# A norm merged with its gate in another order, rows loaded by tile, and squares taken beside a product, in a fused fp32 network on one core

**Profiler page.** One profiled execution on the slowest core, in us unless ns is written; L12 is line 12 of the kernel. 1 busy time (PEld: TensorE's weight loads), 2 busy tenths in 40 slices (PEclk: granted clock), 3 DMA queues, 4 the chain that ended last, 5 costly groups with the idle time before them and its releaser, 6 DMA issues. The chain is left out here.

```text
span 4026.0 us, 51060 instructions
## 1 busy us (share of the span) xinstructions
PE 3423.8 (85%) x21652; PEld 1984.5 (49%) x21652; DVE 1138.6 (28%) x2222; ACT 669.9 (17%) x1254; POOL 324.2 (8%) x463
## 2 busy tenths in 40 slices
PE   6999998999978899897699997897777899587766
PEld 3767476575523455677333332556666447332222
DVE  2314222323321166553200000244444225300000
ACT  1105012111120124331100000213121013100000
POOL 0000000000000000000111111124633000000000
PEclk9999999999989899898899999897787899799999
DMA  3210222424451200004799997311002110599999
GB/s 126 73 63 20 91 80 95 163 99 144 157 217 43 87 7 0 32 11 157 249 396 396 396 396 273 125 37 22 17 14 85 68 42 29 210 361 403 400 403 355
DMA packets 275894, 638.46 MB, mean 159 GB/s; under 512 B 64196, under 2 KB 126996, under 8 KB 268374
## 3 DMA queue, kind: packets, MB, share of 16 engines
q1 hardware_dynamic: 265622, 612.13, 40.8%
q0 software_dynamic: 10048, 23.07, 2.5%
HBM read 594.11 MB, written 41.05 MB: 158 GB/s over the span
## 5 line engine op out<-in xcount | busy, mean ns | idle before, releaser
L391 PE MATMUL bank<-weights_l,hT_l 128*128 128x256 f32 (+3 forms) x1552 | 476.7, 474 | 11.5 <-ACT values_l L321 4.4
L391 PEld LDWEIGHTS bank<-weights_l,hT_l 128*128 128x128 f32 (+1 forms) x1552 | 334.2, 221 | 151.8 <-issue 76.3
L1831 PE MATMUL bank<-expert_weights_l,expert_tokensT_l 128*32 128x512 f32 x3072 | 338.1, 596 | 11.9 <-DMA expert_weights_l<-in_moe_w 10.1
L2036 PE MATMUL bank<-expert_weights_l,expert_tokensT_l 128*64 128x512 f32 x1024 | 239.8, 615 | 82.7 <-DMA expert_weights_l<-in_moe_w 81.7
L386 PE MATMUL bank<-hT_l,weights_l 128*128 128x512 f32 (+1 forms) x832 | 286.4, 506 | 1.0 <-DVE padded_l L2882 1.0
L386 PEld LDWEIGHTS bank<-hT_l,weights_l 128*128 128x128 f32 x832 | 159.9, 193 | 125.3 <-issue 114.8
L1831 PEld LDWEIGHTS bank<-expert_weights_l,expert_tokensT_l 128*32 128x32 f32 x3072 | 107.5, 110 | 228.4 <-issue 227.6
L1705 POOL DMA_INDIRECT expert_rows_l<-normed_rows,row_numbers_l x16 | 15.4, 960 | 2359.0 <-DMA row_numbers_l<-selected_rows 2354.8
L1312 PE MATMUL bank<-hT_l,gate_weights_r 128*128 128x512 f32 x384 | 199.4, 647 | 5.2 <-ACT gate_rows_r L1319 4.6
L2036 PEld LDWEIGHTS bank<-expert_weights_l,expert_tokensT_l 128*64 128x64 f32 x1024 | 78.8, 140 | 233.1 <-issue 177.8
L1866 PE MATMUL bank<-expert_weights_l,rows 128*32 128x512 f32 x1536 | 167.9, 592 | 0.9 <-ACT rows L1906 0.9
(11 more groups left out here) (525 smaller groups left out, 4680.8 us busy)
## 6 DMA issues: line engine op xcount, KB each, us to landing
expert_weights_l<-in_moe_w SPq DMA_DIRECT2D x192, 2048.0 KB, 25.2
ada_weights_r<-in_ada_w SPq DMA_DIRECT2D x48, 1024.0 KB, 4.9
weights_l<-in_w_in SPq DMA_DIRECT2D x9, 2048.0 KB, 7.5
weights_l<-in_w_in SPq DMA_DIRECT2D x15, 1024.0 KB, 5.1
gate_weights_r<-in_w_in SPq DMA_DIRECT2D x24, 512.0 KB, 5.5
weights_l<-in_od_w_in SPq DMA_DIRECT2D x7, 1024.0 KB, 5.6
gate<-gate_rows_r SPq DMA_DIRECT2D x24, 256.0 KB, 5.4
weights_l<-in_ev_w_in SPq DMA_DIRECT2D x3, 2048.0 KB, 7.7
```

Source lines behind the costliest of these rows:

```text
L391: ins = pe.matmul(bank[r:r + x.shape[1], :n], x, w_sb[:, k, :n], start=k == 0, stop=k == kt - 1)
L1831: return pe.matmul(bank[q * STRIP:(q + 1) * STRIP, :], xs[:, k, e, g * STRIP:(g + 1) * STRIP], w[:, j, h * HALF:(h + 1) * HALF], start=k = ...
L2036: ins = pe.matmul(bank[h * S:h * S + S, :], rows(k), ring[r][:, k % DEEP, h * HALF:(h + 1) * HALF], start=k == 0, stop=k == KT - 1)
```

**Starting point.**

| what | value |
|---|---|
| median of 3 runs | 4031.4 us (4030.0 to 4039.46) |
| the profiled execution's own time, and its span | 4027.73 us, 4026.0 us |
| TensorE matmul, weight load | 3423.8 us (85%), 1984.5 us (49%) |
| VectorE, ScalarE, GpSimd | 1138.6 us (28%), 669.9 us (17%), 324.2 us (8%) |
| mean granted TensorE clock | 0.923 |
| HBM read, written | 594.11 MB, 41.05 MB |

**Task.**

```python
o_b = rms_norm(o_fwd + o_bwd, hg_norm_w[layer]) * jax.nn.silu(g_b.reshape(B, S, HG_HEADS, HG_DV))
y_b = jnp.einsum('bsc,cd->bsd', o_b.reshape(B, S, HG_WIDTH), w_proj_b[layer].astype(f32))
merged = jax.nn.sigmoid(zgate_a) * y_a + jax.nn.sigmoid(zgate_b) * y_b
h_res = h_res + jnp.einsum('bsd,de->bse', merged, w_out[layer].astype(f32))
...
y = xf * lax.rsqrt(jnp.mean(jnp.square(xf), -1, keepdims=True) + EPS)   # rms_norm_2, then * gain * (1 + scale) + shift
```

**Change tried.**

- The first gate passes SiLU as its tiles are evicted beside the recurrence; the whole-gate SiLU in the merge is gone.
- The sums of the heads' squares go into four column strips of TensorE, two heads to a strip, where one matmul per head wrote eight rows. Gain and gate are multiplied in by VectorE before and around the statistic; one multiplication per head stays behind the spread.
- The modulation rows and norm gains are loaded at the start of the merge, turned before the spread, and the scales are made between the two large products.
- The squares of X are taken tile by tile behind the last tiles of the `w_out` product, and in the odd layer as the tiles of X land; X is reloaded in six transfers with a signal each. The Square of the last tile is preceded by a Sqrt of one column (`root_table`), there and in `gated_output`.
- The gate rows of the later layers have a signal of their own.

```diff
@@ -1316,7 +1316,7 @@
         act.wait_ge(summed.sem, n + 1)
         if n:
             act.wait_ge(stored.sem, 16 * n)
-        act.copy(out[:, :], bank[:, :]).then_inc(copied.sem, copied.one())
+        act.activation(out[:, :], bank[:, :], ACT.Copy if j else ACT.Silu).then_inc(copied.sem, copied.one())
         sp.wait_ge(copied.sem, at + n + 1)
         sp.dma_start(kept[j][:, ct, :], out[:, :]).then_inc(stored.sem, stored.sixteen())
     sp.wait_ge(stored.sem, stored.n)
...
@@ -1376,19 +1376,23 @@
         gb, za, zb, ya, yb = (sb(name, [P, KT, SEQ]) for name in (
             "gateT", "attention_gateT", "recurrence_gateT", "attention_outT", "merged_outT"))
         w = sb("gain", [P, 1])
-        one_of = sb("one_column_of_ones", [P, 2 * HH - 1])
-        spread = sb("head_to_partitions", [HH, HH, P])
-        rstd = sb("one_by_root", [HH, SEQ])
-        gb_landed, zb_landed, za_landed, ya_landed, context_landed = (Signal(nc, f"{n}_landed") for n in (
-            "recurrent_gate", "recurrence_merge_gate", "attention_merge_gate", "attention_branch", "context_rows"))
+        STRIPS, STRIP = 4, P // 4
+        one_of = sb("columns_of_ones", [P, HH // STRIPS, STRIP])
+        spread = sb("head_to_partitions", [P, HH, P])
+        rstd = sb("one_by_root", [P, SEQ])
+        mod_rows, mod_gains = sb("mod_rows", [2 * 6 * KT, 2, P]), sb("norm_gains", [P, 2, 2, KT])
+        gb_landed, zb_landed, za_landed, ya_landed, context_landed, mod_landed = (Signal(nc, f"{n}_landed") for n in (
+            "recurrent_gate", "recurrence_merge_gate", "attention_merge_gate", "attention_branch", "context_rows",
+            "modulation_rows"))
         squared, summed, shifted, rooted, gated, opened = (Signal(nc, n) for n in (
-            "recurrence_squared", "heads_summed", "statistic_shifted", "statistic_rooted", "gate_ready",
+            "recurrence_squared", "heads_summed", "statistic_shifted", "statistic_rooted", "outputs_gated",
             "merge_gate_ready"))
-        load_columns(core, w[:, :], I["hg_norm_w"], 0, 1)
         width = core.ring[0].shape[2]
         slot = core.chunk % 2
         early = []
         sp.dma_start(gb[:, :, :], gates[0]).then_inc(gb_landed.sem, gb_landed.sixteen())
+        load_columns(core, w[:, :], I["hg_norm_w"], 0, 1, gb_landed)
+        modulation_loaded(core, I, mod_dram, mod_rows, mod_gains, mod_landed)
         for c in range(2):
             if c == 1:
                 for dst, src, signal in ((zb, gates[1], zb_landed), (za, gates[2], za_landed),
...
@@ -1405,40 +1409,53 @@
         core.settle(act)
         core.settle(dve)
         core.settle(pe)
-        dve.memset(one_of[:, :], 0.0).then_inc(core.link_v.sem, core.link_v.one())
+        dve.memset(one_of[:, :, :], 0.0).then_inc(core.link_v.sem, core.link_v.one())
         dve.wait_ge(core.link_v.sem, core.link_v.n)
-        dve.memset(one_of[:, HH - 1:HH], 1.0).then_inc(shifted.sem, shifted.one())
-        dve.tensor_copy(spread[:, :, :], bc(C["ident"][:HH, :HH], P)).then_inc(shifted.sem, shifted.one())
+        per = HH // STRIPS
+        for j in range(per):
+            dve.memset(one_of[:, j, j:j + 1], 1.0).then_inc(shifted.sem, shifted.one())
+            row = C["ident"][:, :].rearrange("p (s r) -> p s r", r=STRIP)[:, :, j]
+            dve.tensor_copy(spread[:, j * STRIPS:(j + 1) * STRIPS, :], bc(row, P)).then_inc(shifted.sem, shifted.one())
+        prepared = shifted.n
         half = HH // 2
         for a in range(0, HH, half):
             act.activation(sq[:, a:a + half, :], oT[:, a:a + half, :], ACT.Square).then_inc(squared.sem, squared.one())
         bank = core.bank[len(core.emptied_by) % len(core.bank)]
-        pe.wait_ge(shifted.sem, 2)
+        pe.wait_ge(shifted.sem, prepared)
         if len(core.emptied_by) >= len(core.bank):
             pe.wait_ge(*core.emptied_by[-len(core.bank)])
-        core.emptied_by.append((shifted.sem, 3))
-        for h in range(HH):
-            if h % half == 0:
-                pe.wait_ge(squared.sem, h // half + 1)
-            ins = pe.matmul(bank[:HH, :], one_of[:, HH - 1 - h:2 * HH - 1 - h], sq[:, h, :], start=h == 0, stop=h == HH - 1)
+        core.emptied_by.append((shifted.sem, prepared + 1))
+        for j in range(per):
+            pe.wait_ge(squared.sem, j + 1)
+            for q in range(STRIPS):
+                ins = pe.matmul(bank[q * STRIP:(q + 1) * STRIP, :], one_of[:, j, :], sq[:, j * STRIPS + q, :],
+                                start=j == 0, stop=j == per - 1)
         ins.then_inc(summed.sem, summed.one())
+        def gate_outputs(a, b):
+            for h in range(a, b):
+                dve.scalar_tensor_tensor(out=oT[:, h, :], in0=oT[:, h, :], scalar=w[:, 0:1], in1=gb[:, h, :],
+                                         op0=ALU.mult, op1=ALU.mult).then_inc(gated.sem, gated.one())
+        dve.wait_ge(gb_landed.sem, gb_landed.n)
+        dve.wait_ge(squared.sem, 1)
+        gate_outputs(0, half)
         dve.wait_ge(summed.sem, 1)
-        dve.tensor_scalar(rstd[:, :], bank[:HH, :], 1.0 / HDK, EPS, ALU.mult, ALU.add).then_inc(shifted.sem, shifted.one())
-        act.wait_ge(shifted.sem, 3)
+        dve.tensor_scalar(rstd[:, :], bank[:, :], 1.0 / HDK, EPS, ALU.mult, ALU.add).then_inc(shifted.sem, shifted.one())
+        act.wait_ge(shifted.sem, prepared + 1)
         act.activation(rstd[:, :], rstd[:, :], ACT.Sqrt).then_inc(rooted.sem, rooted.one())
-        act.wait_ge(gb_landed.sem, gb_landed.n)
-        act.activation(gb[:, :, :], gb[:, :, :], ACT.Silu).then_inc(gated.sem, gated.one())
+        dve.wait_ge(squared.sem, 2)
+        gate_outputs(half, half + 1)
         dve.wait_ge(rooted.sem, 1)
         dve.reciprocal(rstd[:, :], rstd[:, :]).then_inc(shifted.sem, shifted.one())
-        pe.wait_ge(shifted.sem, 4)
-        dve.wait_ge(landed.sem, landed.n)
+        gate_outputs(half + 1, HH)
+        modulation_turned(core, C, mod_rows, mod_landed)
+        pe.wait_ge(shifted.sem, prepared + 2)
         def take(e, h, bank):
-            linked(e, core.link_v, e.scalar_tensor_tensor(out=oT[:, h, :], in0=oT[:, h, :], scalar=w[:, 0:1],
-                                                          in1=bank[:, :], op0=ALU.mult, op1=ALU.mult))
             if h == 0:
-                e.wait_ge(gated.sem, 1)
-            return e.tensor_tensor(oT[:, h, :], oT[:, h, :], gb[:, h, :], ALU.mult)
+                e.wait_ge(gated.sem, gated.n)
+            return e.tensor_tensor(oT[:, h, :], oT[:, h, :], bank[:, :], ALU.mult)
         products(core, HH, lambda pe, h, bank: pe.matmul(bank[:, :], spread[:, h, :], rstd[:, :], start=True, stop=True),
                  take, ready=True)
...
@@ -1457,12 +1474,23 @@
             return e.tensor_tensor(here, here, ya[:, ct, t0:t0 + n], ALU.add)
         dense(core, oT, HH, SEQ, I["w_proj_b"], 0, D, take, transposed=True, who=lambda i: "v", early=early)
-        modulation_columns(core, I, C, mod_dram)
+        modulation_scales(core, C, mod_gains)
+        pe.wait_ge(core.emptied_v.sem, core.emptied_v.n)
+        rows_at = core.emptied_v.n
         dense(core, yb, KT, SEQ, I["w_out"], 0, D,
               lambda e, tt, col, n, ps: e.tensor_tensor(X[:, tt, col:col + n], X[:, tt, col:col + n],
-                                                        ps, ALU.add), who=lambda i: "v", ready=False)
-        for eng in (act, dve):
+                                                        ps, ALU.add), who=lambda i: "v", ready=True)
+        for eng in (act, dve, sp):
             eng.wait_ge(context_landed.sem, context_landed.n)
+        act.wait_ge(opened.sem, opened.n)
+        junk = sq[:, 0:2, :].rearrange("p a b -> p (a b)")
+        for t in [*range(NT, NX), *range(NT)]:
+            if t < NT:
+                act.wait_ge(core.emptied_v.sem, rows_at + (D // width - 1) * NT + t + 1)
+            if t == NT - 1:
+                root_table(core, C)
+            act.activation(junk, X[:, t], ACT.Square, accum_out=ss[:, t:t + 1]).then_inc(step.sem, step.one())
+            act.wait_ge(step.sem, step.n)
...
@@ -1541,28 +1569,45 @@
                         .then_inc(kept.sem, kept.sixteen())
             if i + 1 < blocks * KT:
                 load(i + 1)
-        sp.wait_ge(kept.sem, kept.n)
-def modulation_columns(core, I, C, mod_dram):
-    dve, step = core.nc.vector, core.step
+        for eng in (sp, dve, act):
+            eng.wait_ge(kept.sem, kept.n)
+def modulation_loaded(core, I, mod_dram, rows, g, signal):
+    for layer in range(2):
+        core.load(rows[:, layer, :], mod_dram[layer].rearrange("w (j p) -> (w j) p", p=P), signal)
+        for j, name in enumerate(("norm1_g_2", "norm2_g_2")):
+            load_columns(core, g[:, layer, j, :], I[name], layer * D, KT, signal)
+def modulation_turned(core, C, rows, signal):
+    core.nc.tensor.wait_ge(signal.sem, signal.n)
+    core.nc.vector.wait_ge(signal.sem, signal.n)
```

(75 more changed lines are left out.)

**Outcome.** New time over old: 0.9865, so faster.

| what | before | changed |
|---|---|---|
| median | 4033.16 us (4030.0 to 4039.46, 4 runs) | 3981.56 us (3976.14 to 3986.62, 4 runs) |
| the profiled execution's own time, and its span | 4027.73 us, 4026.0 us | 3977.95 us, 3976.2 us |
| TensorE matmul busy | 3423.8 us | 3400.1 us |
| mean granted TensorE clock | 0.923 | 0.93 |

The changed kernel takes 0.9865 of the time before (95% interval 0.9851 to 0.9878), 51.6 us less by the medians.

What follows compares the result with a forecast made beforehand. The order of short steps on different engines, not any engine's busy time, was taken to set the end; 15 + 7.2 + 7.2 + 2.6 + 3 - 4 = 31 us off gave 4000 us, range 3990 to 4013.

Steps and rivals of the forecast that it cites:

- the w_out product: Branch merge's second product: weights there in time once modulation rows load earlier, 12.3 us, plus 2.6 us at first sum; 15 us.
- The failed step: Sum of the terms, 31 us: holds no term for the gate rows' own signal at the two later attentions.
- squares and table loads: Even and odd layers' norms: five squares and a table load hidden, 7.2 us each; two loads behind gated outputs, 2.6 us.
- the SiLU evictions: Eight evictions beside the recurrence, a 1.28 us table load each and one back: 4 us charged of up to 20.5.
- The mis-sized step: Branch merge: strips cut the sums from 8.74 to about 3 us, but VectorE gates four heads first; 3 us gained.
- The way to a slower kernel: SiLU evictions: every table switch stops TensorE and its clock falls after each; about 4068 us, slower given 0.03.

**Why the prediction fell short: a wait that was not priced.**

**The main cause.** The change takes 51.6 us off (4033.2 to 3981.6 us) by ending or shortening idle time on TensorE in four kinds of place, and the largest single gain, just ahead of that at the w_out product, is one the prediction did not price: the wait of the two later attentions for gate rows that they do not use. The kernel with only the gate rows' signal put back took 3999.0 us, 17 us more than the changed kernel, and the kernel before with only that signal added took 4017.0 us, 18.7 us less than before (ratio 0.9939 to 0.9971). In the traces the idle time ahead of the latent attention's scores went from 7.6 to 1.1 us and the eight passes behind it from 5.5 to 2.8 us; at the neighbourhood attention it was 5.6 to 1.6 us and 3.3 to 1.9 us. The whole lead gained there is about 15 us.

**The failed step.** The prediction summed 15 us for the w_out product, 7.2 + 7.2 + 2.6 for squares and table loads, 3 for the merge, less 4 for the SiLU evictions, and had 31 us and 4000 us. It passed over the fifth part of the change, the separate signal for the gate rows, and so put it at nothing without a reason; the runs showed about 15 us by the traces and 17 to 19 us by the medians. An extra signal looks like tidying; it is the removal of a wait from every engine that settles on the common one. What waited last for it was to be read before: the first scores stand in the trace of the kernel before with 7.61 us idle behind a transfer of modulation rows.

**The mis-sized step.** For the branch merge ahead of its two large products the prediction counted 3 us, as the sum over the heads gets shorter but VectorE gates four heads first; the trace has 10.3 us from the last modulation sum (1146.28 before, 1148.29 after) to the first merged tile (1194.80 and 1186.54). By pieces: 2.4 us since ScalarE's squares no longer wait for the gain to land; 0.1 us from the squares to the statistic, because what the strips' shorter sum saves (3.6 us for 8.7 us) goes into waiting for gate rows and gating four heads; 5.2 us in the spread (15.45 to 10.25 us from its start to the next product), where VectorE has one operation per head and TensorE's granted clock comes back (0.75 over the product, for 0.51); and 2.6 us in the first tile behind it (10.04 to 7.46 us). Widening the contraction from 8 to 128 rows in the kernel before gave 2.8 of the last two. The other 5 us go with the second VectorE operation, by the traces: with 128 rows and two operations per head TensorE stood idle for 4.7 us before the next product and that product began at a clock of 0.82, with one operation it was 0.8 us and 1.00. That operation was not taken out alone.

**The w_out product: right.** The prediction had the weights there in time once the modulation rows are loaded earlier, worth 15 us; 14.6 us were found in the traces (71.8 to 57.2 us from the first merged tile to the first w_out sum), 12.4 us from the gap ahead of the product and 2.2 us from its first sum, which had come late behind that gap. With the modulation rows put back between the products, that stretch was 15.1 us longer and the kernel 10.6 us slower by the medians.

**The squares and table loads: the squares right, the table loads only in part.** 17 us was forecast, for squares taken early or by tile and a table load taken off the chain each time; the traces have 14.1 us. At the even layer's norm it was 5.9 us instead of 7.2: the table load is ordered behind the wait for the last row, so it changed places without leaving the chain. At the odd layer's norm, from the reload's request to one over the root, 19.5 us became 13.7 us, 5.8 us instead of 7.2: the first square started 6.7 us earlier, but the tiles landed about as fast as ScalarE squared them, so that from there on all six squares and the table load stood in its line. Behind the two gated outputs the table load is ordered ahead of the wait, and there the step from the last row to one over the root fell by 1.3 us (3.5 to 2.1 us) and by 1.1 us (3.7 to 2.7 us). With all of it put back the kernel took 3991.6 us, 10 us more. The Trainium skill, "ScalarE: Activation LUTs", section "What ACT_TABLE_LOAD costs", puts the load at about 1283 ns, as every load in these traces measures, and adds a drain of about 1380 ns for each switch. The traces show no such drain at these norms: ahead of the loads at the gated outputs ScalarE was idle for 0.02 us, the next activation starts 0.01 us behind the load, and taking a load off the chain there gave 1.3 and 1.1 us, not 2.7.

**The SiLU evictions: overpriced.** For eight tiles of the first gate that pass SiLU beside the recurrence the prediction charged 4 us, with up to 20.5 us possible. ScalarE made two table loads for the eight SiLU evictions and one more load at an exponential behind them, since copies in between needed none; TensorE's wait for them went from 4.6 to 4.7 us. By the Trainium skill, "ScalarE: Activation LUTs", section "Table sets: the hidden batching unit", cheap functions such as copy are in every set; the trace agrees, with no load at the sixteen plain evictions behind the last SiLU. The way to a slower kernel, a clock that fell at each switch, did not occur: the granted clock from 640 to 1150 us was 0.96 in both.

**What does not add up exactly.** The local gains are 10.3 + 14.6 + 5.9 + 5.8 + 2.4 us and about 15 us for the two waits, 54 us. Against the 31 us of the forecast that is 15 us more for the signal, 7.3 us for the merge and 4 us for the SiLU evictions, and 3.3 us less for the squares, the table loads and the w_out product. The profiled spans differ by 49.8 us. What is missing was lost in stretches that the change does not touch. The changed kernel's trace was 2.0 us behind when the merge began; another execution of it was 1.6 us ahead there, so this is no price of the SiLU evictions. Another 3.3 us went in the odd layer's inputs, in a product that contracts 8 rows (8.3 us instead of 5.5 us) and the one behind it (9.4 instead of 8.8 us); how TensorE's clock fell there is told below.

**What to carry to other kernels.**

A transfer should count on a signal that only its users wait for. Before pricing a change, list every part of the diff and ask for each what its engines waited for in the trace; a change of a few lines at a signal was worth more here than reordering a norm. When work is moved ahead of a wait, look on which side of the wait the instruction really stands, and whether the engine that gets the time was not waiting for something else, as the strips' sum shows.

**What the runs showed of the hardware.**

- The product that spreads one over the root over 8 contracted rows started a pass every 0.85 us (a pass lasts 1.06 us and overlaps the next), at a granted clock of 0.51, the lower level of 1.2 GHz, although TensorE had work without a gap for all 13.9 us. Ahead of it the sum over the heads, which contracts 128 rows into 8 columns, had come up from the lower level (its passes 1057 ns at the slowest, 592 ns at the median). With 128 contracted rows, zeros in 120 of them, the clock of the spread came back: 592 ns at the median, 0.81 for the product. The query of the spread product in the kernel before (duration in ns: minimum, median, maximum):

```profile
L1443 PE MATMUL bank<-one_by_root_l,head_to_partitions_l x16: 1056/1056/1085, 1169.3 to 1182.1; 8*128 8x512 f32 x16
```

and in that kernel with 128 rows:

```profile
L1444 PE MATMUL bank<-one_by_root_l,head_to_partitions_l x16: 592/592/1221, 1163.2 to 1171.5; 128*128 128x512 f32 x16
```

- At another product that contracts 8 rows, in the odd layer's inputs, the clock fell while TensorE had work without a gap. It was granted in full (1.00, 2.4 GHz) over the 10 us ahead, of 128 contracted rows. In the kernel before it stayed so for the product's 5.5 us and was 0.50 in the first 2.5 us of the next product, which contracts 128 rows and whose passes went from 1061 ns to 593 ns at its fifth; in the changed kernel it fell halfway through the 8 rows, to 0.65 over the product. The kernel before, and the changed kernel:

```profile
2642.04 5.53 PE L2949 MATMUL bank<-key_norms_l,pair_rows_l 8*128 8x512 f32 x16
2647.49 8.79 PE L386 MATMUL bank<-hT_l,weights_l 128*128 128x512 f32 x16
```

```profile
2594.48 8.26 PE L3000 MATMUL bank<-key_norms_l,pair_rows_l 8*128 8x512 f32 x16
2602.67 9.35 PE L386 MATMUL bank<-hT_l,weights_l 128*128 128x512 f32 x16
```

- A wait costs more than its own length. Behind the 7.6 us idle for the gate rows, eight score passes took 5.5 us at a granted clock of 0.50, and 2.8 us at 1.00 where the idle time was 1.1 us.
- Four column strips of 32 took the sixteen passes of the heads' sum in 3.6 us where one strip of 8 columns took 8.7 us, though the strips ran at a granted clock of 0.50, in single passes of 1.06 us that overlap, and the one strip at 0.80.
